# Expert gather with experts on partitions: 32 experts of four tokens per transfer, token rows spread into PSUM by TensorE, values summed by packed matmuls

## The chip, the cores and the metric

The kernel runs on one core of one Trainium2 chip. The metric is the time of one execution on the device in microseconds; the median of three runs stands for a kernel.

## The reference, cut to what matters

A decoder layer over 512 tokens of width 1024: a combined projection, a short convolution and a sparse attention side by side, an output projection, and then a retrieval of experts. The change lies in the retrieval and in how the steps around it are ordered. Each token has 8 heads; each head picks its best 16 of 128 x 128 experts through two top-16 lists, so 128 experts per token. Every expert has a row u and a row v of 1024 numbers:

```python
q = (xt @ wq).reshape(t, 8, 2, 128)
sc = jnp.einsum('thcd,hcnd->thcn', q, subkeys)
sv, si = lax.top_k(sc, 16)
best, bi = lax.top_k(cand, 16)              # cand: sums of the two lists' values
eidx = i1 * 128 + i2                        # 128 experts per token
h = jnp.einsum('td,tkd->tk', xc, u[ec])
a = gc * jax.nn.gelu(h)
out = jnp.einsum('tk,tkd->td', a, v[ec])
```

## The kernel before, in words

**First part.** The projections are computed from operands that are split in two rounded fp32r parts (lines 596 and 1089), then the convolution, and for the first tile of 128 tokens the whole front: attention, output projection, norm, queries, keys, top-16 lists. The convolution's remaining channels lie between these steps.

**Gather phase.** u and v lie side by side in DRAM, so that an expert is one row of 8 KB. Per tile of 128 tokens POOL issues 128 indirect DMAs (line 572), one for each expert slot k: partition p receives the row pair of expert k of token p, 1 MB in all. They go into a ring of 8 slots (RING). DVE, ACT and PE work on groups of four gathers (`group`, lines 734, 1015 and the one behind line 1376): DVE multiplies and sums u by the token's normed row in one instruction (line 1376), takes the four results through the polynomial of gelu (lines 1379 to 1383), ACT the tanh (737), DVE the rest and the gate (1385, 1387). For three of the four experts (GPE = 3) ACT scales the identity by the coefficients (`diag`, line 742) and PE adds diag x v into the PSUM tile `acc` with two matmuls of 512 columns (line 1020); the fourth DVE adds itself into `xh` (line 1392). After the two matmuls of an expert `combined` is raised, after line 1392 `vcombined`, and POOL, which waits for them in order, issues the next gather into that slot. After the last group of a tile DVE adds `acc` to `xh` (`finish`, line 1428), and the next tile's first matmul waits for that.

**What sets the order.** Every engine walks the same plan (`schedule`, `run_plan`): after each group stands a gap, and `front_plan` puts the steps of the next tile's front into the gaps by hand: 31 gaps per tile, the attention in the first half, the top-16 work (`keys`, `cand`, `place` on DVE, for each of 8 heads) around the end of the tile and in the first 17 gaps of the tile that uses it. An engine runs its steps strictly in this order. `wide` and `turn` are PSUM tiles of two banks each through which the front's products and transposes pass; `att_ps` collects the attention's values. SP streams the query weights into WQ_SLOTS = 7 slots of 512 KB; heads are taken forwards and backwards in turn, so that 7 of a tile's 16 pieces are still there. The first gather waits for the index list of head 0 alone (idx_ready).

## Time and profile before

| | |
|---|---|
| median of 3 runs | 1744.66 us (1742.77 to 1745.06) |
| span of the profiled execution, first to last instruction | 1737.0 us, 14724 instructions |
| its own time | not recorded apart from the three runs; the median is 7.7 us above its span |
| busy PE, DVE, ACT, POOL | 1281.5, 1343.8, 300.9, 633.6 us |
| moved by DMA | 590.53 MB, of it 536.90 by the gathers |
| mean granted TensorE clock | 0.866 |

Busy times are sums over the span and don't say which engine holds the end up; for that the stretches and the chain of waits are read. The clock is given as a share of 2.4 GHz: 1.00 is 2.4 GHz and 0.50 is 1.2 GHz. The trace has two records for each fp32 matmul, so "x12" under line 1020 is a group's six matmuls.

### The profile page before, as it was taken

What the parts mean: (1) busy time and instruction counts of PE and PEld (TensorE: products, weight loads), DVE (VectorE), ACT (ScalarE), POOL (GpSimd) and SP (SyncE); (2) the same over time, 40 slices, a digit from 0 to 9 for tenths busy, and PEclk for the clock granted to TensorE, in tenths of its full rate; (3) what the DMA queues carried; (4) which work ended last, traced back from release to release, by engine and by line L of the source; (5) the groups of instructions that cost most, each with busy time, mean ns of one, the idle gap of its engine ahead of it and who ended that gap; (6) DMA issues with size and microseconds to landing.
All of it is one profiled execution on the core that took longest, in us unless ns stands there. A gap on an engine that the chain in (4) does not pass through costs nothing.

```text
span 1737.0 us, 14724 instructions
## 1 busy us (share of the span) xinstructions
PE 1281.5 (74%) x4284; PEld 706.3 (41%) x4284; DVE 1343.8 (77%) x3433; ACT 300.9 (17%) x922; POOL 633.6 (36%) x534
## 2 busy tenths in 40 slices
PE   6999868777876767887767677887777656666666
PEld 5878634333443433443334333443444322222222
DVE  4235678999888888999788789988788787786666
ACT  4224111210111111221111112311111111111110
POOL 0000033443433434443443434444434344444442
PEclk9999979879888888998888879988888888888887
DMA  6350698989899999998999999889999899999996
GB/s 248 99 182 25 224 382 341 386 320 345 334 386 390 372 361 381 367 363 329 409 397 390 375 350 388 335 344 357 400 377 381 359 379 386 381 379 372 373 377 252
DMA packets 88554, 590.53 MB, mean 340 GB/s; under 512 B 10400, under 2 KB 11040, under 8 KB 22560
## 3 DMA queue, kind: packets, MB, share of 16 engines
q0 software_dynamic: 73728, 536.90, 78.5%
q1 hardware_dynamic: 14752, 52.76, 8.2%
q8 instruction: 32, 0.52, 0.1%
q14 instruction: 42, 0.34, 0.1%
HBM read 586.48 MB, written 2.10 MB: 339 GB/s over the span
## 4 chain that ended last, share of the span: by engine, by line
PE 33%; DVE 28%; DMA 27%; POOL 6%; issue 4%; ACT 2%; SPq 0%; DVEq 0%; ACTq 0%; POOLq 0%
DMA ring<-uv_dram,idx 27%; PE acc L1020 20%; DVE ring L1376 12%; POOL ring L572 6%; PE acc L806 4%; PE wide L806 3%; DVE xh L1392 2%; PE wide L979 2%; ACT diag L742 1%; ACT pth L737 1%; DVE nmax L1210 1%; PE wide L999 1%; PE wide L855 1%; DVE pt L1381 1%; DVE si L1227 1%
## 5 line engine op out<-in xcount | busy, mean ns | idle before, releaser
L1020 PE MATMUL acc<-ring,diag 128*128 128x512 f32 x1536 | 853.0, 715 | 412.6 <-ACT diag L742 412.5
L572 POOL DMA_INDIRECT ring<-uv_dram,idx x512 | 626.1, 1223 | 906.0 <-PE acc L1020 809.5
L1376 DVE CUSTOM_DVE_ANT_0 ring<-ring,xn 128x1024 f32<-128x1024 f32 x508 | 603.7, 1222 | 176.2 <-DMA ring<-uv_dram,idx 173.7
L1020 PEld LDWEIGHTS acc<-ring,diag 128*128 128x128 f32 x1536 | 342.8, 231 | 874.5 <-issue 437.3
L737 ACT ACTIVATE pth<-pt 128x4 f32<-128x4 f32 x127 | 26.1, 205 | 1049.0 <-DVE pt L1383 1049.0
L1392 DVE SCALAR_TENSOR_TENSOR xh<-ring,pa,xh 128x1024 f32<-128x1024 f32 x127 | 163.1, 1285 | 4.5
L742 ACT ACTIVATE diag<-ident,pa 128x128 f32<-128x128 f32 x381 | 125.3, 392 | 58.0 <-DVE pa L1387 58.0
L999 PEld LDWEIGHTS wide<-probs,stream 128*128 128x128 f32 x1024 | 118.8, 192 | 11.5 <-issue 11.5
L999 PE MATMUL wide<-probs,stream 128*128 128x128 f32 x1024 | 119.5, 275 | 0.0
L1093 DVE TENSOR_TENSOR w_lo<-stream,w_hi 128x1024 fp32r<-128x1024 f32 x22 | 26.8, 1222 | 44.5 <-ACT w_hi L602 44.4
L1385 DVE SCALAR_TENSOR_TENSOR pt<-pth,ph 128x4 f32<-128x4 f32 x127 | 20.6, 162 | 34.5 <-ACT pth L737 34.5
L917 PEld LDWEIGHTS att_ps<-vtok,probsT 128*128 128x128 f32 x320 | 40.6, 192 | 12.4 <-issue 11.0
L682 ACT ACTIVATE probs<-wide,nmax 128x128 f32<-128x128 f32 (+3 forms) x64 | 33.8, 528 | 50.6 <-DVE nmax L1210 48.8
L556 POOL COPY ring<-ring 128x512 f32<-128x512 f32 x1 | 0.6, 613 | 114.6 <-ACT ring L650 114.6
L1376 DVE DVE_READ_ACCUMULATOR2_ANT ph<- 128x1 f32 x508 | 41.1, 81 | 0.0
L917 PE MATMUL att_ps<-vtok,probsT 128*128 128x64 f32 x320 | 39.3, 270 | 0.3 <-ACT probsT L691 0.3
L806 PE MATMUL acc<-xn_hi,w_hi 128*128 128x512 f32 x96 | 38.6, 402 | 0.0
L806 PE MATMUL acc<-xn_hi,w_lo 128*128 128x512 f32 x96 | 37.5, 391 | 0.0
L806 PE MATMUL acc<-xn_lo,w_hi 128*128 128x512 f32 x96 | 37.5, 390 | 0.0
L1227 DVE FIND_INDEX8 si<-sv,keys_s 128x8 uint32<-128x128 f32 x128 | 34.9, 285 | 0.0
L1210 DVE TENSOR_REDUCE nmax<-wide 128x1 f32<-128x128 f32 (+3 forms) x64 | 31.4, 491 | 2.2
L1223 DVE MAX8 sv<-keys_s 128x8 f32<-128x128 f32 x128 | 30.6, 281 | 2.0 <-ACT keys_s L586 1.9
(206 smaller groups left out, 1129.6 us busy)
## 6 DMA issues: line engine op xcount, KB each, us to landing
stream<-wq_dram SPq DMA_DIRECT2D x43, 512.0 KB, 8.6
stream<-wpack_dram SPq DMA_DIRECT2D x30, 512.0 KB, 4.1
ring<-uv_dram,idx POOLq DMA_INDIRECT x512, 8.7
w_out_sb<-w_out_dram SPq DMA_DIRECT2D x2, 2048.0 KB, 8.1
ring<-x_dram SPq DMA_DIRECT2D x4, 512.0 KB, 6.6
xh<-x_dram SPq DMA_DIRECT2D x4, 512.0 KB, 10.6
out_dram<-xn SPq DMA_DIRECT2D x4, 512.0 KB, 6.3
subk<-subk_dram SPq DMA_DIRECT2D x1, 1024.0 KB, 9.3
```

The lines of the kernel that those rows point to most:

```text
L572: nc.gpsimd.indirect_dma_start(out=ring[:, n % RING, :], out_offset=None, in_=A["uv"], in_offset=bass.IndirectOffsetOnAxis(ap=idx[:, t % 2 ...
L737: nc.scalar.activation(pth[:, q, :], pt3[:], ACT.Tanh, scale=GELU_C).then_inc(tanh_ready, 1)
L742: nc.scalar.activation(diag[:, j, :], ident[:], ACT.Copy, scale=pa[:, q, j:j + 1]).then_inc(diag_ready, 1)
L806: ins = nc.tensor.matmul(banks[:, use % 2, :], w[a][:, c, :], xn[b][:, c, :], start=(c == 0 and (a, b) == parts[0]), stop=(c == DC - 1 and ...
L917: ins = nc.tensor.matmul(att_ps[:, b, h * HD:(h + 1) * HD], probsT[:, n % 2, kb * P:(kb + 1) * P], vtok[:, kb, b, (h // HPG) * HD:(h // HP ...
L979: ins = nc.tensor.matmul(wide[:, use % 2, :], lhs, w_out[:, c + CC * (name == "ya"), i * 512:(i + 1) * 512], start=(c == 0), stop=(c == CC ...
L999: ins = nc.tensor.matmul(wide[:, use % 2, a * P:(a + 1) * P], w[:, c, :], xT2[:, c * P:(c + 1) * P], start=(c == 0 and p == 0), stop=(c == ...
L1020: ins = nc.tensor.matmul(acc[:, half, :], diag[:, j, :], ring[:, q * GRP + j, D + half * 512:D + (half + 1) * 512], start=start and j == 0 ...
L1210: v.tensor_reduce(nmax[:, n:n + 1], wide[:, use % 2, 0:(t + 1) * P], AX_X, ALU.max, negate=True).then_inc(max_ready, 1)
L1227: ins = v.max_index(inds[:, k:k + 8], vals[:, k:k + 8], src)
L1376: v.tensor_tensor_reduce(ring[:, s, 0:D], ring[:, s, 0:D], xt, 1.0, 0.0, ALU.mult, ALU.add, ph[:, q, j:j + 1]).then_inc(h_ready, 1)
L1392: v.scalar_tensor_tensor(xh[:, t % 2, :], ring[:, q * GRP + GPE, D:2 * D], pa[:, q, GPE:GPE + 1], xh[:, t % 2, :], ALU.mult, ALU.add).then ...
```

## The change

A gather now fetches 32 experts of four tokens: partition 32b + k holds expert k of token b of the four. There are still 512 gathers of 1 MB (4 passes of two heads, 32 quadruples of tokens each). As the four tokens' rows must lie on 32 partitions each for the dots, PE spreads them: `spread_x` multiplies a selection matrix (made by ACT for each gather, `pick`) by `xcat`, which holds the normed rows as rounded part and remainder (steps `x2_hi` on ACT, `x2_lo` on DVE), with two fp32r matmuls of 512 columns into one of the two PSUM pairs `turn` and `att_ps`. DVE reads the spread rows from there. All four v products of a group go to PE: `values_out`, eight fp32 matmuls with 32 stationary columns, each of the four gathers of a group writing its own 32 partitions of `acc`. The coefficients are written by DVE into a strip of zeros (`zbuf`) whose window gives the stationary operand; no diag on ACT, no addition of line 1392 on DVE. `gelu` has four DVE instructions in place of five. A slot is free after its matmul of the second half (`v_used`).

The indices and gates are turned by PE after each two heads (`q_turn`, `q_out`), so a pass can begin only when two heads are placed. Steps are now put at single gathers: 128 gaps per tile, the front of the next tile begins at gather 34, its top-16 steps stand three gathers apart from gather 88 on to gather 29 of the tile that uses them; in the first tile heads 3 to 7 have a step every two gathers up to gather 29, and START is 22. Transposes and attention values of the later tiles go through `wide`, values with one more ACT copy each (`value_out`), because `turn` and `att_ps` hold the spread rows. `xn2` is one tile instead of two; WQ_SLOTS is 6, KEYS (key score buffers) is 2 instead of 5. `finish` of a tile is at gather 1 of the next, its final norm at gather 2. Loops are written out.

```diff
--- before.py
+++ after.py
@@ -49,11 +49,16 @@
...
-GPE = 3
-ITERS = KTOT // RING
+PASSES = PH // 2
+PER = KTOT // PASSES
+GPP = P // GRP
+NQ = PASSES * GPP
+BLK = 4
+ZG = 3
+SELS = 3
 SLOTS = 4
-WQ_SLOTS = 7
-KEYS = 5
+WQ_SLOTS = 6
+KEYS = 2
 
 
...
+    put(at + 7, "dve", "norm2")
+    put(at + 9, "dve", "x2_scale")
+    at += 10
     for h in range(PH):
-        put(17 + step * h, "act", "pq_out", h)
-        put(17 + step * h, "pe", "ps", h)
-        put(18 + step * h, "act", "ps_out", h)
-    for h in range(PH):
-        put(16 + step * h, "pe", "pq", h)
+        put(at + 9 * h, "pe", "pq", h, 0)
+        put(at + 9 * h + 1, "pe", "pq", h, 1)
+        put(at + 9 * h + 2, "act", "pq_out", h)
+        put(at + 9 * h + 2, "pe", "ps", h)
+        put(at + 9 * h + 3, "act", "ps_out", h)
     for n in range(3 * PH):
-        gap, h = topk(n), n // 3
-        put(gap, "dve", ("keys", "cand", "place")[n % 3], h)
-        if n % 3 == 1:
-            put(gap, "act", "best_exp", h)
-        if n % 3 == 2:
-            put(gap, "dve", "gates", h)
+        put_topk(put, n, at + 4 + 3 * n)
+    put(NQ - 2, "act", "x2_hi")
+    put(NQ - 1, "dve", "x2_lo")
     return plan
...
+    rest, put = plan_of(NQ)
+    for h in range(FIRST_PS, PH):
+        at = 6 * (h - FIRST_PS)
+        put(at, "pe", "pq", h, 0)
+        put(at + 1, "pe", "pq", h, 1)
+        put(at + 2, "act", "pq_out", h)
+        put(at + 2, "pe", "ps", h)
+        put(at + 4, "act", "ps_out", h)
+    for n in range(9, 3 * PH):
+        put_topk(put, n, 1 + 2 * (n - 9))
+    for t in range(1, TILES):
+        inside[t][1]["dve"].append((t - 1, ("finish",)))
+        inside[t][2]["dve"].append((t - 1, ("final_norm",)))
...
                     if n >= RING:
-                        group, j = n // GRP - 2, n % GRP
-                        if j < GPE:
-                            pool.wait_ge(combined, GPE * group + j + 1)
-                        else:
-                            pool.wait_ge(vcombined, group + 1)
+                        pool.wait_ge(v_used, n - RING + 1)
                     nc.gpsimd.indirect_dma_start(
                         out=ring[:, n % RING, :], out_offset=None, in_=A["uv"],
-                        in_offset=bass.IndirectOffsetOnAxis(ap=idx[:, t % 2, k:k + 1], axis=0),
+                        in_offset=bass.IndirectOffsetOnAxis(ap=idxq[:, r, q % GPP:q % GPP + 1], axis=0),
                     ).then_inc(landed[n % RING], 16)
 
-        CONSTS = 14
+        CONSTS = 18
 
...
+                        act.wait_ge(att_free, 2 * t + b)
+                    nc.scalar.activation(atmp[:, h * HD:(h + 1) * HD], wide[:, use % 2, 0:HD],
+                                         ACT.Copy).then_inc(wide_free[use % 2], 1)
+                elif name == "x2_hi":
+                    act.wait_ge(x2_scaled, t + 1)
+                    if t:
+                        act.wait_ge(xb_full, t * NQ)
+                    nc.scalar.activation(xcat[0:64, 0, :], xn2[0:64, :], ACT.Copy).then_inc(x2_hi, 1)
+                    nc.scalar.activation(xcat[64:P, 1, :], xn2[64:P, :], ACT.Copy).then_inc(x2_hi, 1)
+                    nc.scalar.activation(xcat[0:64, 1, :], xn2[64:P, :], ACT.Copy).then_inc(x2_hi, 1)
                 elif name == "pq_out":
                     evac(("pq", t, i), pq[:, i % 2, 0:2 * P], cols=2 * P)
                 elif name == "ps_out":
...
+            def pick(n):
+
+
+                _, i, j = gather_at(n % NQ)
+                if n == 0:
+                    act.wait_ge(sel_parts, 2)
+                if n >= SELS:
+                    act.wait_ge(xb_full, n - SELS + 1)
+                nc.scalar.activation(sel[:, n % SELS, :], block_cols[:, :, :].rearrange("p b k -> p (b k)"), ACT.Copy,
+                                     scale=one_row[:, j % 2, i:i + 1]).then_inc(sel_ready, 1)
+
+            def gather_work(t, q):
+
+                n = t * NQ + q
+                if n == 0:
+                    for m in range(SELS):
+                        pick(m)
+                if n + SELS < TILES * NQ:
+                    pick(n + SELS)
+                if q % GRP == GRP - 1:
+                    group = (t * NQ + q) // GRP
+                    z = pt[:, group % 2, :]
+                    act.wait_ge(poly_ready, group + 1)
+                    nc.scalar.activation(z, z, ACT.Tanh, scale=GELU_C).then_inc(tanh_ready, 1)
...
+
+                    pe.wait_ge(place_ready, t * PH + 2 * i + 2)
+                    pe.wait_ge(gates_ready, t * PH + 2 * i + 2)
+                    use = WIDE[("q", t, i)]
+                    wait_free(pe, wide_free, use)
+                    cols = ident[:, :].rearrange("p (j b i) -> p b i j", j=GRP, b=BLK)
+                    for b in range(BLK):
+                        rows = slice(GPP * b, GPP * b + GPP)
+                        nc.tensor.matmul(wide[rows, use % 2, 0:GPP], idxp[:, i % 2, :], cols[:, b, :, :],
+                                         start=True, stop=True, skip_group_check=True)
+                        ins = nc.tensor.matmul(wide[rows, use % 2, GPP:2 * GPP], gatep[:, i % 2, :], cols[:, b, :, :],
+                                               start=False, stop=True, skip_group_check=True)
+                    ins.then_inc(wide_full[use % 2], 1)
...
+            def values_out(group):
+
+
+                t, i = group // (NQ // GRP), group % (GPP // GRP)
+                first = group % (NQ // GRP) == 0
+                if first and t:
+                    pe.wait_ge(acc_read, 2 * t)
+                pe.wait_ge(z_ready, group + 1)
+                for half in range(2):
+                    for j in range(GRP):
+                        n = group * GRP + j
+                        at = 32 * (n % (ZG * GRP)) + 7 - i
+                        ins = nc.tensor.matmul(acc[32 * j:32 * j + 32, half, :], zbuf[:, at:at + 32],
+                                               ring[:, n % RING, D + half * 512:D + (half + 1) * 512], start=first,
+                                               stop=(group % (NQ // GRP) == NQ // GRP - 1), skip_group_check=True)
+                        if half == 1:
+                            ins.then_inc(v_used, 1)
+
+            def spread_x(n):
+
+
+                t, q = n // NQ, n % NQ
+                _, i, j = gather_at(q)
+                if q == 0:
+                    pe.wait_ge(x2_lo, 2 * t + 2)
+                if n >= 2:
+                    pe.wait_ge(dotted, n - 1)
+                pe.wait_ge(sel_ready, n + 1)
+                for half in range(2):
+                    ins = nc.tensor.matmul(xb[n % 2][:, half, :], sel[:, n % SELS, :], xcat[:, j // 2, half * 512:(half + 1) * 512],
+                                           start=True, stop=True)
+                ins.then_inc(xb_full, 1)
+
+            def gather_work(t, q):
+
+                n = t * NQ + q
+                if n == 0:
+                    for use in range(len(TURN) - 2, len(TURN)):
+                        wait_read(pe, turn_free, use)
+                    pe.wait_ge(att_free, 2)
+                    spread_x(0)
+                    spread_x(1)
+                if n and n % GRP == 0:
+                    values_out(n // GRP - 1)
+                if n + 2 < TILES * NQ:
+                    spread_x(n + 2)
+
+            run_plan("pe", step, gather_work)
+            values_out(TILES * NQ // GRP - 1)
...
+                v.scalar_tensor_tensor(idxp[:, h // 2 % 2, h % 2 * TOPK:(h % 2 + 1) * TOPK], ij[:, 0, :], float(P),
+                                       ij[:, 1, :], ALU.mult, ALU.add).then_inc(place_ready, 1)
+                dve.wait_ge(place_ready, t * PH + h + 1)
...
+            def indices_out(t, r):
+
+                use = WIDE[("q", t, r)]
+                wait_full(dve, wide_full, use)
+                v.tensor_copy(idxq[:, r, :], wide[:, use % 2, 0:GPP]).then_inc(idx_ready, 1)
...
                     dve.wait_ge(x2_scaled, t + 1)
+                elif name == "x2_lo":
+                    dve.wait_ge(x2_hi, 3 * t + 3)
+                    v.tensor_tensor(xcat[64:P, 0, :], xn2[0:64, :], xcat[0:64, 0, :], ALU.subtract).then_inc(x2_lo, 1)
+                    v.tensor_tensor(xcat[64:P, 1, :], xn2[64:P, :], xcat[64:P, 1, :], ALU.subtract).then_inc(x2_lo, 1)
+                    dve.wait_ge(x2_lo, 2 * t + 2)
+                elif name == "finish":
+                    finish(t)
...
-
-            def group(i, q, first=False, t=None):
...
+            def gather_work(t, q):
+
+                n = t * NQ + q
+                group, j = n // GRP, n % GRP
+                s = n % RING
+                dve.wait_ge(landed[s], 16 * (n // RING + 1))
+                dve.wait_ge(xb_full, n + 1)
+                v.tensor_tensor_reduce(ring[:, s, 0:D], ring[:, s, 0:D], xb[n % 2][:, :, :].rearrange("p a d -> p (a d)"),
+                                       1.0, 0.0, ALU.mult, ALU.add, ph[:, group % 2, j:j + 1]).then_inc(dotted, 1)
+                if j == GRP - 1:
+                    gelu(t, q // GPP, q % GPP // GRP, group)
+
+            def gelu(t, r, i, group):
+
+                x, z = ph[:, group % 2, :], pt[:, group % 2, :]
+                dve.wait_ge(dotted, GRP * (group + 1))
+                then(v.scalar_tensor_tensor(z, x, 0.044715, x, ALU.mult, ALU.mult))
+                v.scalar_tensor_tensor(z, z, 1.0, x, ALU.add, ALU.mult).then_inc(poly_ready, 1)
+                then(v.tensor_tensor(pg[:], bcast(x, BLK), gm[:, r, GRP * i:GRP * i + GRP, :], ALU.mult))
+                dve.wait_ge(tanh_ready, group + 1)
+                if group == 0:
+                    dve.wait_ge(z_zero, 1)
+                if group >= ZG:
+                    dve.wait_ge(v_used, GRP * (group - ZG + 1))
+                slots = zbuf[:, 0:32 * ZG * GRP].rearrange("p (z j b c) -> p z j b c", z=ZG, j=GRP, b=BLK)
+                v.scalar_tensor_tensor(slots[:, group % ZG, :, :, 7], bcast(z, BLK), 1.0, pg[:], ALU.add,
+                                       ALU.mult).then_inc(z_ready, 1)
 
             def finish(t):
 
-                dve.wait_ge(combined, (t + 1) * 2 * ITERS * GPE)
-                dve.wait_ge(vcombined, (t + 1) * 2 * ITERS)
+                dve.wait_ge(v_used, (t + 1) * NQ)
                 for half in range(2):
                     cols = slice(half * 512, (half + 1) * 512)
                     v.tensor_tensor(xh[:, t % 2, cols], xh[:, t % 2, cols], acc[:, half, :],
```

## Rows read from the trace of the kernel before

**Rows 1.** The page: GB/s in 40 slices and the chain that ended last, by line.
```profile
GB/s 248 99 182 25 224 382 341 386 320 345 334 386 390 372 361 381 367 363 329 409 397 390 375 350 388 335 344 357 400 377 381 359 379 386 381 379 372 373 377 252
...
DMA ring<-uv_dram,idx 27%; PE acc L1020 20%; DVE ring L1376 12%; POOL ring L572 6%; PE acc L806 4%; PE wide L806 3%; DVE xh L1392 2%; PE wide L979 2%; ACT diag L742 1%; ACT pth L737 1%; DVE nmax L1210 1%; PE wide L999 1%; PE wide L855 1%; D
```

**Rows 2.** Windows by tile: length, busy PE, PEld, DVE, ACT, POOL, clock, DMA share, GB/s.
```profile
213.30:615.90 402.60, 296.06 (x1043) 163.41 (x1041) 337.17 (x926) 64.72 (x227) 164.14 (x134) 0.85 0.92 361
615.90:991.50 375.60, 278.09 (x914) 146.87 (x914) 319.16 (x830) 63.90 (x212) 159.91 (x128) 0.88 0.95 374
991.50:1372.80 381.30, 289.72 (x962) 154.13 (x962) 321.28 (x829) 67.53 (x212) 155.99 (x128) 0.87 0.94 369
1372.80:1727.90 355.10, 225.24 (x389) 90.26 (x388) 260.12 (x611) 40.21 (x139) 146.03 (x122) 0.80 0.93 369
```

**Rows 3.** Timeline of tile 3: start us, us, engine, line, operation [idle before].
```profile
1591.60 5.42 PE L1020 MATMUL acc<-ring,diag 128*128 128x512 f32 x12 [2.02 <-ACT diag L742]
...
1600.45 1.22 DVE L1376 CUSTOM_DVE_ANT_0 ring<-ring,xn 128x1024 f32<-128x1024 f32 x1 [1.26 <-DMA ring<-uv_dram,idx]
...
1601.71 0.16 DVE L1379 TENSOR_TENSOR pt<-ph 128x4 f32<-128x4 f32 x1
...
1603.61 7.35 PE L1020 MATMUL acc<-ring,diag 128*128 128x512 f32 x12 [6.60 <-ACT diag L742]
...
1607.67 0.93 POOL L572 DMA_INDIRECT ring<-uv_dram,idx  x1 [7.68 <-PE acc L1020]
...
1607.90 1.22 DVE L1376 CUSTOM_DVE_ANT_0 ring<-ring,xn 128x1024 f32<-128x1024 f32 x1 [1.25 <-DMA ring<-uv_dram,idx]
...
1610.36 1.23 DVE L1376 CUSTOM_DVE_ANT_0 ring<-ring,xn 128x1024 f32<-128x1024 f32 x1 [1.22 <-DMA ring<-uv_dram,idx]
...
1614.64 1.23 DVE L1376 CUSTOM_DVE_ANT_0 ring<-ring,xn 128x1024 f32<-128x1024 f32 x1 [0.36 <-DMA ring<-uv_dram,idx]
```

**Rows 4.** Windows inside the same stretch of tile 3, columns as in rows 2.
```profile
1592.00:1600.00 8.00, 5.01 (x12) 1.90 (x10) 4.01 (x7) 0.13 (x1) 5.90 (x5) 1.00 0.99 408
1600.90:1607.20 6.30, 3.59 (x5) 1.53 (x6) 5.18 (x12) 1.19 (x4) 0.00 (x0) 0.50 1.01 424
1609.00:1610.00 1.00, 1.00 (x4) 0.43 (x3) 0.13 (x2) 0.00 (x0) 0.48 (x1) 1.00 0.86 197
```

**Rows 5.** Groups by line and form: count, busy us, mean ns, idle before.
```profile
L1376 DVE CUSTOM_DVE_ANT_0 ring<-ring,xn 128x1024 f32<-128x1024 f32 x508 | 603.7, 1222 | 176.2 <-DMA ring<-uv_dram,idx 173.7
...
L1392 DVE SCALAR_TENSOR_TENSOR xh<-ring,pa,xh 128x1024 f32<-128x1024 f32 x127 | 163.1, 1285 | 4.5
L742 ACT ACTIVATE diag<-ident,pa 128x128 f32<-128x128 f32 x381 | 125.3, 392 | 58.0 <-DVE pa L1387 58.0
...
L1093 DVE TENSOR_TENSOR w_lo<-stream,w_hi 128x1024 fp32r<-128x1024 f32 x22 | 26.8, 1222 | 44.5 <-ACT w_hi L602 44.4
...
L602 ACT ACTIVATE w_hi<-stream 128x1024 fp32r<-128x1024 f32 x22 | 22.9, 1052 | 5.6 <-PE wide L840 5.5
...
L1341 DVE TENSOR_TENSOR xh<-xh,wide 128x512 f32<-128x512 f32 x8 | 5.5, 684 | 6.5 <-PE wide L979 6.4
...
L1344 DVE TENSOR_TENSOR xn<-xh,ln_sb 128x512 f32<-128x512 f32 x8 | 5.6, 699 | 0.3
...
L1428 DVE TENSOR_TENSOR xh<-xh,acc 128x512 f32<-128x512 f32 x8 | 5.1, 683 | 17.9 <-PE acc L1020 17.9
```

**Rows 6.** Timeline before the first gather.
```profile
204.49 0.49 DVE L1223 MAX8 sv<-keys_s 128x8 f32<-128x128 f32 x2 [1.93 <-ACT keys_s L586]
...
213.29 1.14 POOL L572 DMA_INDIRECT ring<-uv_dram,idx  x1 [32.21 <-DVE idx L1260]
```

**Rows 7.** DMA issues of the page: KB each, median us to landing.
```profile
stream<-wq_dram SPq DMA_DIRECT2D x43, 512.0 KB, 8.6
```

**Rows 8.** Chain in the first part: start us, us, what, 24 rounded matmuls.
```profile
137.85 5.68 PE acc L806 x24
```

**Rows 9.** Line 1020's records: ns min/median/max, first and last start us.
```profile
L1020 PE MATMUL acc<-ring,diag x1536: 592/592/1222, 233.0 to 1727.2; 128*128 128x512 f32 x192
```

514 lines of the change are left out of this document (269 added, 245 removed).

## The prediction

> **What bounds it now.** I read the page first. From slice 6 on DMA moves 320 to 409 GB/s, and the chain that ended last consists of the gathers' flights (27%), PE's sums of v (20%), DVE's dots (12%) and POOL's issues (6%): the loop through the ring, not one engine [rows 1]. The tiles take 402.6, 375.6, 381.3 and 355.1 us at 361 to 374 GB/s; DVE is busy 337, 319, 321 and 260 us of them [rows 2]. The fourth tile has no next front to work at and still takes 355.1/32 = 11.1 us per group of four gathers.
>
> Why 11.1, the timeline of that tile shows [rows 3]. While DMA has work, gathers land 2.46 us apart (dots at 1607.90 and 1610.36), 9.9 us per group. Call T = 1600.4 the landing of a group's last gather. Its dot and gelu end at T+2.6, PE begins at T+3.2 after the diag, the first slot is issued again at T+7.3 and issued by T+8.2, and lands at T+14.2 (1614.64), where an unbroken queue would have delivered at T+12.4. From the end of an issue to the landing are 6.0 us, so POOL must be done by T+6.4. The windows show both faces: 408 and 424 GB/s with the queue full, 197 in the microsecond from 1609 [rows 4]. PE is late because the clock had fallen: 0.50 from 1600.9, when PE had idled since 1597.0, to 1607.2, against 1.00 in the burst before [rows 4]. Six matmuls take 5.42 us at full clock and 7.35 here [rows 3], 0.427 us a record at full clock and twice that at half (both less the 0.3 us of the end).
>
> **The change by parts.**
>
> *DVE.* Removed: 127 additions of 1.285 us, 163 us [rows 5]. Gelu from the last dot's end to the addition takes 1.37 us now (1601.71 to 1603.08) [rows 3]; four instructions with one handoff to ACT and back give about 1.0: 127 x 0.37 = 47 us. The dots remain; their second operand comes from PSUM, for which half-width instructions show no price (684 ns with a PSUM operand, 699 without) [rows 5]. Added: x2_lo, 8 instructions of 1.222 us by the fp32r subtraction, 10 us, and 16 times two small instructions, 8 us. Net -192 us, 48 per tile.
>
> *ACT.* Removed 381 diags of 392 ns, added 512 selections of about the same size (+51 us), 12 copies of up to 1.05 us (+13) and 48 small ones. ACT was busy 40 to 68 us per tile [rows 2]; all of it lies beside other work, as a selection is made two gathers ahead. Only steps queued behind one that waits for DVE could make it late.
>
> *PE.* Added: 1024 fp32r matmuls; 24 take 5.68 us [rows 8], 0.237 each, 0.47 us per gather, 243 us at full clock. They hide behind the flight of two later gathers, unless PE is held by values or front steps; DVE's dot waits for them, they for the dot two earlier. Sums of v: eight matmuls of two records per group instead of six. No row has matmuls that write different 32-partition strips beside each other. The ends: one after another, 16 x 0.427 = 6.8 us; all four strips at once, 1.7 us. I take 3.9: the two records of one matmul write the same strip and, I assume, follow each other, while the next strip may start with the second. The first slot is then free after 2.6 us at full clock (ends: 4.3 and 1.3), the last three each 0.4 later; before it was 1.7, then 1.7 each.
>
> *Loop.* POOL is done with the first slot at T + 2.3 (dot and gelu, no diag) + 2.6 + 0.26 + 0.93 = T+6.1 at full clock: just in time, as before (3.2+1.7+1.2). With a first half at 1.2 GHz the 2.6 become 4.3: T+7.8 instead of T+8.2. So the loop hardly gets shorter. With the later slots free sooner I book -5 us for tile 3. From z to the next z PE and DVE need 3.9 + 0.5 + two dots 2.3 + gelu 1.0 + handoffs 0.5 = 8.2 us, under 9.9.
>
> *Tiles 0 to 2* take 47.5, 20.5 and 26.2 us more than tile 3, 94 together, with 197 us more DVE work [rows 2]. The change takes 144 of these 197 away and spreads the steps over single gathers. Not all 94 follow: the query weights pass through the same queues, the first gather's flight of 8 us stays, and heads 3 to 7 of the first tile are packed densely. I take 60%: -56 us.
>
> *First gather.* It is issued at 213.29, one head's lists after 204.49 [rows 6]. Now a second head comes first, +8.7. Before head 0, ACT's three copies (3 x 1.05) and DVE's two subtractions (2 x 1.22) lie on the path, of which 1.4 fits in a wait: +4.2. q_turn and q_out: 16 short records and three handoffs, +1.7. Together +14.6.
>
> *Smaller.* At a tile's end DVE waited 17.9/4 = 4.5 us for acc [rows 5]; now x2_lo (2.4) and the first spread and values behind it cost about as much, +1 in all. Three more weight loads of 512 KB (46 instead of 43) [rows 7] fill SP's queue and DMA for 3.7 us, mostly hidden, +1. With KEYS = 2 ACT's ps_out waits for DVE's cand two heads earlier; behind it is queued ACT's next selection, three gathers ahead, nothing. POOL's memset of zbuf ends long before DVE's first input lands: nothing. End: values of the whole last group behind one another, +2.
>
> Sum against the profiled execution: +14.6 - 56 - 5 + 1 + 1 + 2 = -42.4, a span of 1694.6 and, with the 7.7 us by which the median lies above the span, 1702 us, 2.4% faster.
>
> *Two rules weighed.* The windows show 408 and 424 GB/s with the queue full [rows 4], over the phase 361 to 374. The Trainium skill (DMA: Bandwidth & Descriptors, "Where 436 GB/s comes from") says that for transfers from HBM the HBM side at about 358 GB/s binds. By that rule the gathers would be at their limit already and the sum would be the later start alone, 1759 us; it is a rival below. The traces contradict it: 424 held for 6.3 us.
> Each group now alternates between the whole array and 32-column strips. A record lasts 592 ns at full clock [rows 9] against 427 of spacing, 0.165 us that a drain would expose. The Trainium skill (TensorEngine Tiling (Array Packing), "Key Properties") says that changing the tiling mode drains the engine. By it the sum would be up to 2 x 0.165 x 128 = 42 us worse, an estimate; without it zero.
>
> **The rivals.**
>
> *A, strips all at once.* The first slot is free after 1.3 us at full clock, POOL done at T+4.8, and DMA hardly waits: 2.47 x 128 = 316 us for tile 3, some 327 with its start and end, 350 for the others and 8 of first flight. 227.9 + 1050 + 8 + 327 + 11 = 1624, median near 1632. For it: the full queue's rate [rows 4]. Against: DVE still has 85% work in those tiles.
>
> *B, not packed at all* (the change doesn't do what it says): 6.8 us per group, the loop of PE and DVE 6.8+0.5+2.3+1.0+0.5 = 11.1 to 11.3 us and front steps of PE (tile 1 has 278 us of PE against 225 in tile 3) [rows 2] in the same loop: 367 us for tile 3, 402 to 415 for the others: 227.9 + 1219 + 367 + 11 = 1825, median 1833. It decides as soon as the strips' matmuls take over 5.5 us per group.
>
> *C, slower by the clock.* PE's work in the light stretches gets thinner: 0.47 us per gather and a burst of 3.9. If the clock stays at 1.2 GHz, the loop is 7.7 + 0.95 + 3.8 = 12.5 us per group, 400 per tile, median near 1835. It decides from a mean granted clock under about 0.65; at 0.75 the loop is as long as now. For it: 0.50 after 4 us of idling [rows 4], 0.80 in tile 3 against 0.88 in tile 1 [rows 2]. Against: PE no longer idles so long.
>
> *D, DVE's work was hidden.* The excess of tiles 0 to 2 comes from loads and waits of the steps, not from DVE's sum, or the 361 to 374 GB/s of the phase are already what the gathers can have (0.03 of the 0.14); then +14.6 and little else remain: 1753 to 1761. For it: tile 3, light on DVE, is only 6% faster than tile 1.
>
> **How the numbers follow.** Forecast with its own spread of about 1665 to 1740: 0.45. A 0.15, B 0.13, C 0.10, D 0.14, 0.03 left for anything else. About 0.2% (3.5 us) is what a measurement of this kernel can tell from no change. Faster: the forecast but for 0.03 of its upper tail, A, and 0.04 of mild forms of C: 0.61. Same: 0.06. Slower: B, most of C and D, 0.33. The range goes from A to between D and B, 1635 to 1810; outside are most of B, a part of C and the far end of A, 0.2.
>
> **What the new profile would show.** First gather at about 228. Tile ends (DVE's additions of acc) 365 to 385 us apart, the last tile near 350. The group of values: its eight matmuls spread over some 4 us at full clock; over 6 means B, under 2.5 means A. POOL's first issue of a group 5 to 7 us after the last landing. DVE's busy sum near 1150. The clock between 0.75 and 0.95. The prediction is wrong if the strips don't overlap, if DVE waits for spread rows and not for landings, or if landings under a full queue are no longer 2.5 us apart.

## The result, and the profile after

The changed kernel takes 1757.82 us (median of 4 runs, 1750.97 to 1760.19) against 1743.72 for the kernel before, measured beside it: ratio 1.0084, 95% interval 1.0059 to 1.0109, 0.8% slower. In a later set (run after_again) the ratio was 1.0050, interval 1.0023 to 1.0077. 1702 had been forecast.

The page after: engines, chain by line, the costliest groups.

```profile
span 1758.5 us, 18875 instructions
...
PE 1258.2 (72%) x6076; PEld 667.4 (38%) x6076; DVE 1178.3 (67%) x3216; ACT 374.3 (21%) x1109; POOL 495.6 (28%) x539
...
DMA ring<-uv_dram,idxq 28%; PE acc L1195 11%; DVE ring L1601 8%; POOL ring L697 6%; PE att_ps L1212 4%; PE acc L949 4%; PE wide L1164 4%; PE wide L1144 3%; PE turn L1212 3%; PE wide L949 3%; PE wide L1049 2%; DVE bi L1435 1%; DVE best L1431 1%; PE wide L998 1%; DVE cand L1433 1%
...
L697 POOL DMA_INDIRECT ring<-uv_dram,idxq x512 | 487.1, 951 | 1064.1 <-PE acc L1195 896.8
...
L1212 PE MATMUL att_ps<-xcat,sel 128*128 128x512 f32 x512 | 228.5, 534 | 236.4 <-DVE ph L1601 235.0
...
L1195 PE MATMUL acc<-ring 128*32 128x512 f32 x2048 | 348.7, 815 | 7.3 <-DVE ring L1619 7.2
```

DVE has 165 us less work than before (192 had been forecast), and the span is 21.5 us longer. Two kinds of waiting are seen: POOL waits 896.8 us for PE's sums of v, and PE's spreads wait for DVE's dots.

The windows by tile answer to [rows 2], columns as there.

```profile
231.10:629.60 398.50, 272.25 (x1335) 138.57 (x1336) 294.80 (x867) 82.20 (x275) 126.24 (x132) 0.79 0.91 363
629.60:1013.70 384.10, 274.13 (x1363) 138.44 (x1363) 278.14 (x776) 82.65 (x263) 121.94 (x128) 0.80 0.92 367
1013.70:1397.60 383.90, 280.45 (x1411) 144.45 (x1412) 280.32 (x776) 85.24 (x263) 121.69 (x128) 0.82 0.93 367
1397.60:1749.70 352.10, 227.16 (x904) 84.42 (x903) 206.54 (x516) 54.76 (x167) 117.20 (x124) 0.72 0.94 371
```

DVE is busy 41 to 54 us less in each tile, and the tiles last 4.1 us less, 8.5 more, 2.6 more and 3.0 less than before. Their length did not follow DVE's sum.

**The start.** PE, ACT and POOL in the timeline before the first gather, for [rows 6]:

```profile
200.59 5.44 PE L1164 MATMUL wide<-probs,stream 128*128 128x128 f32 x32 [0.88 <-ACT probs L844]
...
206.06 0.38 ACT L711 ACTIVATE probsT<-wide 128x256 f32<-128x256 f32 x1 [5.72 <-PE wide L1164]
206.34 1.04 ACT L859 ACTIVATE xcat<-xn 64x1024 fp32r<-64x1024 f32 x1
207.41 1.05 ACT L860 ACTIVATE xcat<-xn 64x1024 fp32r<-64x1024 f32 x1
208.49 1.06 ACT L861 ACTIVATE xcat<-xn 64x1024 fp32r<-64x1024 f32 x1
209.57 0.47 ACT L711 ACTIVATE keys_s<-wide,rstd 128x256 f32<-128x256 f32 x1
...
231.13 1.12 POOL L697 DMA_INDIRECT ring<-uv_dram,idxq  x1 [49.41 <-DVE idxq L1484]
```

The key scores of head 0 (keys_s) come behind the three copies of x2_hi. The first gather leaves at 231.13, 17.8 us later than before.

**The tile's end.** PE, DVE and POOL in the timeline where tile 2 ends:

```profile
1387.09 0.19 DVE L1619 SCALAR_TENSOR_TENSOR ring<-pt,pg 128x16 f32<-128x16 f32 x1 [0.37 <-DVE pg L1612]
1387.18 0.42 DVE L1446 TENSOR_TENSOR cand<-sv 128x256 f32<-128x256 f32 x1
...
1390.40 1.22 DVE L1576 TENSOR_TENSOR xcat<-xn,xcat 64x1024 fp32r<-64x1024 f32 x1
1391.65 1.22 DVE L1577 TENSOR_TENSOR xcat<-xn,xcat 64x1024 fp32r<-64x1024 f32 x1
...
1392.93 1.22 PE L1212 MATMUL turn<-xcat,sel 128*128 128x512 f32 x2 [9.76 <-DVE xcat L1577]
1393.94 1.06 PE L1212 MATMUL att_ps<-xcat,sel 128*128 128x512 f32 x2
1394.93 2.46 PE L1195 MATMUL acc<-ring 128*32 128x512 f32 x16
...
1397.66 0.94 POOL L697 DMA_INDIRECT ring<-uv_dram,idxq  x1 [12.97 <-PE acc L1195]
```

The coefficients of tile 2's last group are ready at 1387.28. PE could sum, but its next instruction in the order is the spread for the next tile, which waits for x2_lo, and on DVE x2_lo stands behind the second step of a head's lists (cand). PE sums 7.7 us late, and POOL has no slot for 13 us. The first two groups of a tile take 31.2, 32.7 and 31.0 us at the three ends, 94.9 in all, against 70.6 before: +24.3 us. (A group's time here and below runs from the start of the fourth dot of the group before it to that of its own fourth dot.)

So the 21.5 us by which the span grew are +17.8 at the start, +24.3 at three tile ends, and -20.6 for everything else, where -58 had been forecast (-56, -5, and +3 for weights and end).

**The strips.** PE in the timeline of tile 1 and of tile 3, and windows inside both bursts:

```profile
844.74 3.60 PE L1144 MATMUL wide<-w_out_sb,convT 128*128 128x512 f32 x8
848.27 1.93 PE L1195 MATMUL acc<-ring 128*32 128x512 f32 x16
850.12 0.74 PE L1212 MATMUL turn<-xcat,sel 128*128 128x512 f32 x2
850.70 0.60 PE L930 MATMUL wide<-ident,attn 128*128 128x128 f32 x4
...
1543.05 3.50 PE L1195 MATMUL acc<-ring 128*32 128x512 f32 x16
...
1546.81 0.94 POOL L697 DMA_INDIRECT ring<-uv_dram,idxq  x1 [5.41 <-PE acc L1195]
```
```profile
1543.10:1546.50 3.40, 3.40 (x18) 0.57 (x17) 1.23 (x2) 0.40 (x1) 0.00 (x0) 0.53 0.99 366
848.30:850.10 1.80, 1.80 (x17) 0.38 (x16) 1.72 (x2) 0.00 (x0) 0.00 (x0) 1.00 0.00 0
```

The eight matmuls, 16 records, take 1.93 us at a granted clock of 1.00 and 3.50 at 0.53: the four strips run together, not in the staggered way taken in the prediction (3.9 at full clock). One after another they would need 6.8 there by the prediction's estimate; run serial below shows 7.03. In the thin stretches of tile 3 the burst meets a clock near the half one, after PE had mostly waited, so the loop sees 3.3 to 3.5 us there (median of the last 24 groups 3.34).

### The profile page after: what moved, and what is told of

Read it like the earlier page. It is cut to its first block, busy times and chain, and to the rows that moved or that the text cites. A ratio compares the mean times of both kernels' runs of the same rounds, so it can differ in the third digit from the quotient of the medians.

```text
span 1758.5 us, 18875 instructions
## 1 busy us (share of the span) xinstructions
PE 1258.2 (72%) x6076; PEld 667.4 (38%) x6076; DVE 1178.3 (67%) x3216; ACT 374.3 (21%) x1109; POOL 495.6 (28%) x539
## 4 chain that ended last, share of the span: by engine, by line
PE 37%; DMA 28%; DVE 21%; issue 7%; POOL 6%; ACT 1%; SPq 0%; POOLq 0%; DVEq 0%; ACTq 0%
DMA ring<-uv_dram,idxq 28%; PE acc L1195 11%; DVE ring L1601 8%; POOL ring L697 6%; PE att_ps L1212 4%; PE acc L949 4%; PE wide L1164 4%; PE wide L1144 3%; PE turn L1212 3%; PE wide L949 3%; PE wide L1049 2%; DVE bi L1435 1%; DVE best L1431 1%; PE wide L998 1%; DVE cand L1433 1%
## 5 line engine op out<-in xcount | busy, mean ns | idle before, releaser
L697 POOL DMA_INDIRECT ring<-uv_dram,idxq x512 | 487.1, 951 | 1064.1 <-PE acc L1195 896.8
L1601 DVE CUSTOM_DVE_ANT_0 ring<-ring,turn 128x1024 f32<-128x1024 f32 x256 | 312.2, 1219 | 157.0 <-DMA ring<-uv_dram,idxq 132.0
L1601 DVE CUSTOM_DVE_ANT_0 ring<-ring,att_ps 128x1024 f32<-128x1024 f32 x256 | 311.8, 1218 | 144.3 <-DMA ring<-uv_dram,idxq 139.9
L1212 PE MATMUL att_ps<-xcat,sel 128*128 128x512 f32 x512 | 228.5, 534 | 236.4 <-DVE ph L1601 235.0
L1212 PE MATMUL turn<-xcat,sel 128*128 128x512 f32 x512 | 220.2, 516 | 213.8 <-DVE ph L1601 176.3
L1195 PE MATMUL acc<-ring 128*32 128x512 f32 x2048 | 348.7, 815 | 7.3 <-DVE ring L1619 7.2
L885 ACT ACTIVATE sel<-block_cols,one_row 128x128 fp32r<-128x128 f32 x512 | 198.2, 395 | 355.8 <-PE turn L1212 250.8
L1212 PEld LDWEIGHTS turn<-xcat,sel 128*128 128x128 f32 x512 | 90.6, 222 | 413.7 <-DVE ph L1601 282.6
L1212 PEld LDWEIGHTS att_ps<-xcat,sel 128*128 128x128 f32 x512 | 97.6, 232 | 310.9 <-DVE ph L1601 304.2
L1195 PEld LDWEIGHTS acc<-ring 128*32 128x32 f32 x2048 | 66.4, 137 | 206.5 <-issue 157.3
```

The source lines that it names most:

```text
L697: nc.gpsimd.indirect_dma_start(out=ring[:, n % RING, :], out_offset=None, in_=A["uv"], in_offset=bass.IndirectOffsetOnAxis(ap=idxq[:, r, q ...
L885: nc.scalar.activation(sel[:, n % SELS, :], block_cols[:, :, :].rearrange("p b k -> p (b k)"), ACT.Copy, scale=one_row[:, j % 2, i:i + 1]) ...
L1195: ins = nc.tensor.matmul(acc[32 * j:32 * j + 32, half, :], zbuf[:, at:at + 32], ring[:, n % RING, D + half * 512:D + (half + 1) * 512], st ...
L1212: ins = nc.tensor.matmul(xb[n % 2][:, half, :], sel[:, n % SELS, :], xcat[:, j // 2, half * 512:(half + 1) * 512], start=True, stop=True)
L1601: v.tensor_tensor_reduce(ring[:, s, 0:D], ring[:, s, 0:D], xb[n % 2][:, :, :].rearrange("p a d -> p (a d)"), 1.0, 0.0, ALU.mult, ALU.add, ...
```

## The experiments

All ratios are to the kernel before, measured beside it. The columns from the first dot on are of one profiled execution each; a tile by its dots runs from the fourth dot of the last group of the tile before (tile 0: from the first dot) to the fourth dot of its own last group.

```
kernel        median   ratio   95% interval      first  first 2 groups     tiles by their dots, us
                                                 dot    of tiles 1, 2, 3
before        1743.72                            221.5  23.3 23.2 24.1     385.5 375.4 380.3 359.1
after         1757.82  1.0084  1.0059 to 1.0109  240.0  31.2 32.7 31.0     376.5 383.4 384.8 358.7
after_again   1752.52  1.0050  1.0023 to 1.0077  239.9  32.8 31.3 32.4     376.5 384.8 380.7 358.6
ends          1737.84  0.9973  0.9949 to 0.9997  239.9  24.2 23.8 23.8     372.8 378.3 381.5 347.3
start         1752.73  1.0055  1.0032 to 1.0077  238.1  32.6 32.0 30.8     374.7 382.9 380.4 354.8
both          1736.85  0.9957  0.9936 to 0.9978  237.5  24.2 23.8 23.8     376.1 379.5 377.4 351.7
both_light    1735.92  0.9949  0.9927 to 0.9971  233.7  24.3 24.2 23.8     378.1 375.7 375.9 353.1
load          1775.21  1.0174  1.0143 to 1.0205  240.0  33.1 34.7 34.9     385.5 387.2 388.7 358.0
before_light  1723.09  0.9886  0.9856 to 0.9915  221.3  23.5 23.1 23.1     372.5 376.3 375.5 360.6
before_thin   1726.46  0.9904  0.9878 to 0.9930  221.2  23.5 23.7 22.8     380.0 374.9 373.8 360.8
before_both   1705.20  0.9780  0.9753 to 0.9808  221.7  21.9 22.2 22.3     368.1 369.6 368.0 360.9
thin_weights  1723.41  0.9893  0.9869 to 0.9917  239.6  25.3 24.9 25.4     368.5 369.2 371.8 351.4
thin_queries  1731.89  0.9932  0.9909 to 0.9955  238.3  23.8 24.9 24.0     371.3 373.3 377.0 354.9
thin_both     1715.54  0.9844  0.9819 to 0.9868  240.2  25.2 25.4 25.1     368.1 371.1 365.7 352.7
fill          1791.86  1.0288  1.0268 to 1.0308  237.9  24.4 25.5 25.5     387.8 393.8 403.2 349.3
placed        1755.26  1.0065  1.0039 to 1.0090  239.6  31.8 31.5 31.6     377.1 393.0 388.4 357.3
serial        2052.20  1.1772  1.1752 to 1.1792  239.8  34.0 33.8 33.8     438.8 471.4 474.4 405.8
```

**Run ends: the order at the tile's end.**

```diff
                 if n and n % GRP == 0:
                     values_out(n // GRP - 1)
-                if n + 2 < TILES * NQ:
+                if q == 0 and t:
+                    spread_x(n)
+                    spread_x(n + 1)
+                if q < NQ - 2:
                     spread_x(n + 2)
...
-        inside[t][2]["dve"].append((t - 1, ("final_norm",)))
+        inside[t][8]["dve"].append((t - 1, ("final_norm",)))
```

and x2_lo put ahead of the cand at gather 127.

> The changed kernel with three moves at the tile's end: DVE's x2_lo stands ahead of the cand at gather 127, PE sums the finished group (values_out) before it spreads the next tile's first two rows, and final_norm stands at gather 8 instead of 2. Theory 1 (the tile end lost 24.3 us because values_out stands behind a spread that waits for cand and x2_lo, so that POOL gets no slot for 13 us): the first two groups of tiles 1 to 3 take 23 to 27 us instead of 31 to 33, the whole is 15 to 24 us shorter than the changed kernel, 1734 to 1743, so level with the kernel before or just under it. Rival (the end is lost to the flight of gathers and to DVE's finish, which both stay): at most 5 us shorter, 1753 or more.

Measured 0.9973, with an interval that ends just under 1. The ends fell to 71.8 us in all, 23 less than after, and the whole is 19 us under the first take of after and 13 under the second. PE and POOL in the timeline of run ends at the end of tile 1:

```profile
1009.80 1.92 PE L1196 MATMUL acc<-ring 128*32 128x512 f32 x16
1011.66 0.73 PE L1213 MATMUL turn<-xcat,sel 128*128 128x512 f32 x2
```

No wait of PE for xcat is left in this run, where after has 30.1 us of it at the three ends. Theory 1 stands: the order at the tile's end, with nothing else changed, turned the change from a loss into a small gain. Which of the three moves does how much was not told apart.

**Runs start, both, both_light: the first gather.** start moves x2_hi and x2_lo behind the second head's lists; both is ends and start; both_light also takes cand and place of the third head off the path to the first dot.

```diff
-    put(18, "act", "x2_hi")
-    put(18, "dve", "x2_lo")
...
+    put(START - 1, "act", "x2_hi")
+    put(START, "dve", "x2_lo")
```

> The changed kernel with the first tile's x2_hi and x2_lo moved behind the second head's lists (x2_lo behind q_out, before the third head). Theory 1 (these five instructions stand on the path to the first gather): first gather at 224 to 226 instead of 231.1, the whole 5 to 7 us shorter. Rival (they fit in waits, or the time comes back in the first group since the third head's lists stand before the first dot): first gather earlier, the whole shorter by under 2 us.

> The changed kernel itself once more, beside the runs of this call, so that the steps of a few us are compared on one chip: 1751 to 1760 us, ratio 1.006 to 1.011. Tile ends (first two groups of tiles 1 to 3) 31 to 33 us again.

> Runs ends and start together: the moves at the tile's end and x2_hi and x2_lo behind the second head's lists. If the two losses are separate, as theory 1 has it: 20 plus 5 us under the changed kernel, 1730 to 1735, some 0.6% under the kernel before. If the start's gain comes back in the first group: 1736 to 1740.

> Run both, and of the third head only keys stands ahead of the first dot; its cand and place follow at gathers 1 and 3, the rest of the first tile's steps after them (last at 33 instead of 29), and four heads instead of five are scored ahead. In run start the first gather is issued at 225.2 and the first dot begins only at 238.1, since 8.7 us of the third head stand before it. If that dot's lateness costs: first dot at 231 to 233 and the whole 3 to 6 us under run both. If the ring's eight gathers cover it: within 2 us.

In run start the first gather leaves 5.9 us earlier (POOL in its timeline, before the third head's lists are done):

```profile
225.19 1.12 POOL L697 DMA_INDIRECT ring<-uv_dram,idxq  x1 [43.85 <-DVE idxq L1484]
```

but the first dot starts only 1.9 us earlier, at 238.1, as 8.7 us of the third head stand before it. The ratio of 1.0055 lies between the two takes of the changed kernel, so start alone is not told from nothing. both and both_light are the best of these versions, 0.4% and 0.5% under the kernel before; their steps against ends and against each other, 1 to 4 us, are within the intervals. Of the expectation for both_light the first dot came true nearly (233.7); its 3 to 6 us are not shown.

**Runs load and before_light: what DVE's sum is worth.** load adds one pass of DVE per group to the changed kernel, before_light takes nearly all of one away from the kernel before.

```diff
+                if group:
+                    dve.wait_ge(vorder, extra[0])
+                extra[0] = mark(v.scalar_tensor_tensor(lnf[:], lnf[:], 1.0, lnf[:], ALU.mult, ALU.max))
```
```diff
-                v.scalar_tensor_tensor(xh[:, t % 2, :], ring[:, q * GRP + GPE, D:2 * D], pa[:, q, GPE:GPE + 1],
-                                       xh[:, t % 2, :], ALU.mult, ALU.add).then_inc(vcombined, 1)
+                v.scalar_tensor_tensor(xh[:, t % 2, 0:8], ring[:, q * GRP + GPE, D:D + 8], pa[:, q, GPE:GPE + 1],
+                                       xh[:, t % 2, 0:8], ALU.mult, ALU.add).then_inc(vcombined, 1)
```

> The changed kernel with one more DVE pass of 1024 elements over a constant row behind each group's gelu (about 1.2 to 1.3 us, where the kernel before had its addition of line 1392), 128 of them, some 155 to 165 us of DVE work. If DVE's sum held tiles 0 to 2 as the prediction took it: 48 to 60 us longer. If DVE's work is hidden behind the flights (rival D): under 15 us longer. If DVE and PE wait for each other at each gather and every microsecond between dots counts: 80 to 160 us longer.

> The kernel before with line 1392 cut to 8 of its 1024 columns: it leaves out nearly all of every fourth expert's contribution, so DVE has some 145 to 155 us less work and nothing else changes (PE, ACT, DMA, start, tile ends as before). By the prediction's step, 60% of the excess of tiles 0 to 2: 45 to 60 us shorter, 1685 to 1700. By rival D (DVE's work was hidden): 0 to 15 us shorter. If the rest of the change ate what DVE gave, this run shows the 45 to 60 and the tiles fall to 355 to 385.

What DVE's dots waited for in run after, then the same and the added group of run load, and the groups by line of run before_light:

```profile
DVE ring L1601 <- DMA ring<-uv_dram,idxq: 271.9, 237, 2.8
```

```profile
DVE ring L1602 <- DMA ring<-uv_dram,idxq: 171.0, 154, 2.9
...
L1624 DVE SCALAR_TENSOR_TENSOR lnf<-lnf 128x1024 f32<-128x1024 f32 x128 | 155.9, 1218 | 0.0
```
```profile
L1376 DVE CUSTOM_DVE_ANT_0 ring<-ring,xn 128x1024 f32<-128x1024 f32 x508 | 608.9, 1224 | 278.9 <-DMA ring<-uv_dram,idx 276.8
...
L1392 DVE SCALAR_TENSOR_TENSOR xh<-ring,pa,xh 128x8 f32<-128x8 f32 x127 | 28.9, 228 | 4.5
```

155.9 us more made the changed kernel 16 us longer by the first take of after and 22 by the second, 10 to 14% of the work; the dots waited 171.0 us for landings instead of 271.9, so 101 us of the added work went where DVE had waited before. 134.2 us less (163.1 of [rows 5] minus 28.9) made the kernel before 19.9 us shorter (1.14% of 1743), 15%. Of the 134 us, 103 went into waiting for landings: DVE's dots waited 173.7 us for DMA in [rows 5] and 276.8 here. Some 101 us of the 134 lay in tiles 0 to 2 (41.1 against 7.3 us of line 1392 in each), and by the dots these tiles became 17 us shorter. This is the step of the prediction that fails: DVE's sum was mostly hidden, in both kernels. What it was worth lay a little above the 0 to 15 us that I had written for rival D (the interval reaches from 15 to 25), and far below the 45 to 60 of the forecast.

**Runs thin_weights, thin_queries, thin_both, before_thin, before_both: what else fills the tiles.** The weight loads of tiles 1 to 3 are cut to an eighth of their bytes (thin_weights on ends, before_thin on before); the query projection to two of eight matmuls (thin_queries on ends); thin_both is both of these; before_both is before_light and before_thin.

```diff
-                    sp.dma_start(stream[:, slot, :], A["wq"][what]).then_inc(streamed[slot], 16)
+                    w = 128 if t else D
+                    sp.dma_start(stream[:, slot, 0:w], A["wq"][what][:, 0:w]).then_inc(streamed[slot], 16)
```
```diff
-                    for c in range(DC):
+                    for c in range(2 if t else DC):
```

> The kernel of run ends (1737.8 us), with the query weight loads of tiles 1 to 3 cut from 512 to 64 KB each (it leaves out most of those weights, so later tiles search with partly stale ones; the work of every engine stays). In these tiles some 30 loads, 13 to 14 MB less, worth 32 us at 420 GB/s. Theory 1 (the excess of tiles 0 to 2 over tile 3 is to a third the weights' share of DMA, which the prediction did not take out of its 94 us): 20 to 35 us shorter. Rival (PE and DVE hold these tiles, DMA has room): under 8 us shorter.

> The kernel of run ends with pq's halves in tiles 1 to 3 of two matmuls in place of eight (it leaves out six eighths of the query projection there, so these tiles pick other experts); 1.6 to 1.8 us less of PE at full clock for each of 48 halves, some 80 us in all, DVE, ACT and DMA as before. If PE's strict order holds tiles 0 to 2 (pq ahead of values_out and spread): 15 to 35 us shorter than run ends. If DVE or DMA hold them: under 6 us.

> The kernel before with the query weight loads of tiles 1 to 3 cut from 512 to 64 KB (it leaves out most of those weights; the work of every engine stays). Some 27 loads, 12.4 MB less, 29 us of DMA at 424 GB/s. If the weights' share of DMA made a third of the 94 us by which tiles 0 to 2 exceeded tile 3: 20 to 30 us shorter. If DMA had room and the engines' steps made the excess: under 10 us shorter.

> Runs before_light and before_thin together (it leaves out most of every fourth expert and most of the later tiles' query weights). If DVE's additions and the weights' loads cover each other, so that each alone brings little: clearly more than the sum of the two, 45 to 70 us under the kernel before. If they are separate terms: the sum of the two, 19.5 plus that of before_thin. If both hide behind the strict order of the steps: less than the sum.

> Runs thin_weights and thin_queries together, on the kernel of run ends. Alone they gave 14 and 5 to 7 us. If PE's queries and DMA's weights cover each other: 30 us or more under run ends, 1708 or less. If separate: about 20, 1717. If both hide behind the order of steps in PE and DVE: 1720 or more.

By the ratios: weights 16.7 us in the kernel before and 13.9 on ends; queries 7.1 on ends; before_both 38.4 against a sum of 36.6; thin_both 22.5 against a sum of 21.0. Each alone is small, and within the intervals (some 4 us each way) they add up: nothing shows that they cover each other. Each costs a part of its own size (weights about half of their 29 to 32 us of DMA, DVE's work a seventh, PE's query matmuls a tenth: 71.3 us busy instead of 146.5). By the dots, tiles 0 to 2 of the kernel before exceed three times tile 3 by 64 us, and in before_both by 23 (368.1 + 369.6 + 368.0 - 3 x 360.9). The other 30 of the prediction's 94 come from where its windows were cut: 17 in tile 0, which it counted from the first issue to the sum over acc and so with the first flight, and three times the 4 us by which its tile 3 (355.1) is shorter than tile 3 by the dots (359.1).

**Runs fill and serial: PE's clock and the packing.** fill puts three matmuls that add zero behind each spread; serial makes the sums of v 128 columns wide.

```diff
+                if q >= GRP:
+                    for _ in range(3):
+                        nc.tensor.matmul(acc[0:32, 0, 0:P], zbuf[:, 384:416], ident[:],
+                                         start=False, stop=False, skip_group_check=True)
```
```diff
-                        ins = nc.tensor.matmul(acc[32 * j:32 * j + 32, half, :], zbuf[:, at:at + 32],
+                        at -= 32 * j
+                        ins = nc.tensor.matmul(acc[:, half, :], zbuf[:, at:at + P],
```

> The kernel of run ends with three fp32 matmuls of 128 columns behind every spread but the first four of a tile, whose stationary operand is zero, so that they add nothing to acc; about 0.2 us each at full clock. They leave the work in front of DVE as it is and fill PE's gaps. If the half clock at the head of PE's bursts costs (rival C in a mild form; run ends has 0.7 granted in tile 3): the granted clock rises to 0.9 or more and the whole is 5 to 20 us shorter. If DMA holds the groups by now: within 4 us. If they stand in the way of values_out and spread_x: 5 to 40 us longer.

> The kernel of run ends with values_out's eight matmuls of a group 128 columns wide in place of 32, onto all partitions of acc, so that no two can run beside each other (it lets the coefficients of neighbouring gathers in, the amount of work of the other engines stays). Measures what packing is worth. By the trace of after (16 records in 1.95 us at full and 3.3 to 3.6 us at half clock when packed) one after another they take 6.8 us at full clock. By rival B's sum of the prediction (loop of 11.1 to 11.3 us per group): 80 to 100 us longer than run ends. If the clock rises by PE's longer work and the first slots come free while the later ones are summed: only 20 to 50 us longer.

The last 24 groups of tile 3 in windows, of run ends and of run fill:

```profile
1468.00:1720.00 252.00, 162.31 (x574) 51.66 (x574) 132.29 (x289) 39.55 (x117) 86.91 (x93) 0.73 0.98 397
```
```profile
1525.20:1772.90 247.70, 198.44 (x1156) 107.30 (x1156) 132.34 (x289) 38.27 (x117) 86.18 (x92) 0.93 0.98 402
```

The granted clock rises from 0.73 to 0.93, and 24 groups take 247.7 us instead of 252.0. The same stretch takes 256.0, 257.1, 253.6, 259.3 and 256.5 us in runs both, both_light, thin_weights, thin_queries and thin_both, which have the same loop at 0.69 to 0.71; so by these pairs the low clock costs 4 to 12 us there, and DMA is busy 98% of the time in both windows. In tiles 0 to 2 the fillers (444 us of PE in all) stand in the way and cost 15 to 22 us each; the whole is 55 us longer. So PE work of this size costs time where there is front work, and none in tile 3's last groups. Rival C is out as the cause.

PE's group and one burst of run serial:

```profile
L1197 PE MATMUL acc<-ring 128*128 128x512 f32 x2048 | 984.0, 637 | 23.6 <-DVE ring L1624 23.2
...
732.00 7.03 PE L1197 MATMUL acc<-ring 128*128 128x512 f32 x16
```

984 us busy against 352 in ends, and the kernel is 314 us longer than ends. Both numbers that I had written were far too low. They took a loop of 11.1 to 11.3 us per group. Tile 3's last 24 groups come near it, at 11.1 or 12.8 us each, 11.9 on the mean, but the groups of tile 1 take 14.7. PE is busy 409 of tile 1's 471 us, and DMA 77% of them: 7 us of sums, the spreads and the front steps follow one another. Without packing this change would be no option.

**Run placed: top-16 steps behind gelu only.**

```diff
-        put_topk(put, n, at + 4 + 3 * n)
+        put_topk(put, n, at + 7 + 4 * (5 * n // 6))
```

with pq's halves at gathers 4g and 4g+1 and best_exp one gather later.

> The kernel of run ends with the steps of later tiles' queries placed by the group: pq's halves at gathers 4g and 4g+1 (behind values_out), a top-16 step only at gathers 4g+3 (behind gelu), 20 groups for 24 steps instead of 18, best_exp one gather later on ACT. Theory 1 (steps that fall between a group's last landing and values_out stretch the loop; groups 0 to 7 and 22 to 31 take 12 to 15 us against 10.3 in tile 3): 8 to 25 us shorter than run ends. Rival (what these groups lack is DMA's time for the weights and DVE's sum, wherever the steps stand): within 4 us.

Slower than ends by 16 us (its profiled execution, from which its tiles are, spans 1769.6 us, above its median). Two steps at gather 3 of a tile make its second group 14 us instead of 8, and the three ends take 94.9 us again; the rest of tiles 1 to 3 is 7 us longer, 1 shorter and 2 longer than in ends. The theory that a group's steps only had to be moved behind gelu found no support.

## Why the prediction was wrong, point by point

- **Direction and size.** 1702 was forecast and 1757.8 measured, slower instead of faster; it is inside the range (1635 to 1810), and at rival D (1753 to 1761). D's reason, that DVE's work was hidden, is shown for 85 to 90% of it by load and before_light. But D's sum (start +14.6 and little else) meets the number by luck: it lacks +24 at the tile ends and -20 elsewhere.
- **Tiles 0 to 2, -56: the step that failed.** "I take 60%" of 94 us for DVE's sum, a share that no row stood behind. In before_light 101 us less of DVE's work in tiles 0 to 2 gave 17 us there, where the step's own rate (56 for 144) makes 39. The excess was a difference of spans laid to one engine because that engine's busy time differed too. By the runs it is in the kernel before about 20 us of DVE's additions, 17 of weight loads, 23 left over in before_both, and 30 of how the windows were cut. What the 23 consist of is not separated; the order of PE's and DVE's steps is my guess. Nor is it known why the changed kernel got so little: with the tile ends mended (ends) its tiles 0 to 2 are 9 us shorter by the dots than before, with 124 us less DVE work in them, where before_light's rate makes 21. More PE work, three more weight loads and the new order of the steps stand against it, and no run tells them apart.
- **Tile ends, +1: wrong by 23.** The prediction named x2_lo and the first spread, but priced them as durations. It did not ask what is queued behind the spread that waits, which was values_out. Shown by ends, for the three moves together.
- **First gather, +14.6: +17.8.** The missing 3 us lie ahead of the copies, at a term that the step did not have: PE's pq of head 0 ended 3.4 us later (200.59 + 5.44 against 198.90 + 3.74 in the kernel before): it began 1.7 us later and took 1.7 longer, at a granted clock of 0.68 against 1.00. From there to the first MAX8 of head 0 the copies and subtractions added 4.3 (4.2 forecast), and from that MAX8 to the issue it was 10.2 (8.7 + 1.7 forecast).
- **Strips, 3.9 us: 1.93 at full clock.** Of the kind of rival A, without its time. A had "DMA hardly waits"; tile 3's last 24 groups took 10.5 us each in ends (11.1 in the kernel before) where 9.9 is an unbroken queue's, and its first eight 11.9, as steps of four heads still lie there. By the dots tile 3 gave -0.4 in after, and -12, -7 and -6 in ends, both and both_light, instead of -5.
- **What was to be seen.** POOL's first issue 6.2 us after the last landing (1546.81, dot at 1540.61; 5 to 7 forecast), clock 0.811, last tile 352: as forecast. DVE's busy sum 1178 instead of 1150. None of the three signs of being wrong appeared: the strips overlap, DVE's dots waited 271.9 us for landings, and under a full queue landings are still 2.47 us apart (dots at 1538.14 and 1540.61). They did not watch the step that failed.
- **A slip in a rival.** C's 1835 leaves out the 11 us behind the last tile that A and B count: 227.9 + 4 x 400 + 11, with the 7.7, makes 1847. C asked for a clock under 0.65, and 0.811 was granted.
- **The two rules.** With one core in use, the gathers held 397 to 402 GB/s over 250 us in ends and fill. The Trainium skill (DMA: Bandwidth & Descriptors, "Where 436 GB/s comes from") puts the bound for transfers from HBM near 358 GB/s; the measurement decides against that here, although the sum by it, 1759, is close to the result: the runs show other causes. The other rule is that of the Trainium skill (TensorEngine Tiling (Array Packing), "Key Properties"), a drain at each change of tiling mode. The rows agree that a change costs something: in the timeline above a matmul of the same mode begins 0.16 us before the modelled end of the one ahead (850.12 + 0.74 against 850.70), and at a change of mode 0.07 or 0.08 (844.74 + 3.60 against 848.27, 848.27 + 1.93 against 850.12). So a change costs about 0.09 us of PE by these rows, half the 0.165 of the estimate. That makes 23 us of PE over 256 changes, an estimate; no run isolates what it did to the time.

## What to carry to other kernels

Before an engine's removed work is booked as time, take it away in the kernel before, with everything else left alone, or at least look at how long that engine waits for the bound resource: 134 us freed on DVE became 103 us of more waiting for DMA. Where a step is put into a strict order with a wait, price what is queued behind the wait on its engine: here a finished sum stood behind the spread for the next tile, which cost 23 us over three tile ends, and a new order there turned 0.5 to 0.8% slower into 0.3% faster. Packing was worth 314 us, half of the 632 us of PE work that it saves, while 75 us less of PE's query matmuls gave 7 and 156 us more on DVE cost 16 to 22: what an engine's work is worth depends on how much of it there is and what waits behind it.

## What the runs showed of the hardware

- Four 32-column strips side by side: 16 records of 512 columns in 1.93 us at full clock, 3.50 near half clock. The same 16 records over all 128 columns, one after another, take 7.03 at full clock (serial).
- DVE's multiply-and-sum takes the same time with its second operand in PSUM (1219 ns) as with it in SBUF (1222 ns, [rows 5]).
- A DVE scalar_tensor_tensor of 8 columns takes 228 ns (before_light), and one of 1024 columns 1218 (load).
- Small fillers raised the granted clock of a thin stretch from 0.73 to 0.93, and the stretch took 247.7 us against 252.0 to 259.3 in the runs without them.
